# Prompt rounds of a hybrid encoder's second attention: maxima and exponentials in pairs, scores earlier, values last

## The chip, the cores and the metric

One core of a Trainium2 chip runs the whole inference step. The metric is device time in microseconds (us), the median of the runs shown. The profile is of one execution. TensorE (PE; PEld is its weight load), VectorE (DVE), ScalarE (ACT), GpSimd (POOL) and SyncE (SP, the DMA queue) run in parallel. Each takes its own instructions in order and waits for the others at semaphores.

## The reference

A trunk of two layers, one prompt of 1024 tokens and one sample of 64 new tokens with 2048 cached. Layer 0 has a sliding-window attention beside RWKV-7 time mixing. Layer 1, the odd one, has two attentions whose outputs go into one projection; each layer ends in an MLP. What matters here is layer 1's attentions:

```python
# mixer C, differential: 4 heads, two maps m for each
s = jnp.einsum('bqhmd,bshmd->bhmqs', qb, k) * HEAD_DIM ** -0.5 - slopes * dist
p = softmax(where(allowed, s, -inf))
o = einsum('bhqs,bshe->bqhe', p[:, :, 0] - lam * p[:, :, 1], v)
# mixer D: 8 query heads on 2 key heads; an index selects 256 keys for each query
index = einsum('bqhs,bqh->bqs', relu(q_idx . k_idx), w)
top_val, top_idx = lax.top_k(index, n_sel)
p = softmax(s of the selected keys); o = p @ v of the selected keys
```

The kernel doesn't gather in D. It computes scores of all keys and adds a penalty to those not selected.

## The kernel before, in words

The stage changed is `odd_attention`. The prompt's 1024 queries are eight tiles of 128; tile n attends to 128 x (n+1) keys. A unit is a tile and a mixer: C0 is tile 0 of mixer C. Each unit has four rounds i: in C a round is a head with its two maps, in D a pair of query heads, one for each key head. In either case a round has two halves h = 0, 1.

A round does, for each half: `load_queries` (ScalarE: queries and slopes), `scores` (TensorE, both halves in one call: keys by queries in PSUM, then distances, for D from 384 keys on the penalties, and the diagonal's corner), `maximum` (VectorE), `exponentials` (ScalarE: exp with the sum), `turn_group` (TensorE turns the probabilities, four tiles to a PSUM bank, two banks in turn), `move_group` (ScalarE moves them from PSUM to SBUF), `value_group` (TensorE: probabilities by values). Then `normalise` (VectorE) scales both halves' results. After the fourth round `turn_outputs` (TensorE) and `move_outputs` (ScalarE) put the unit's outputs back as rows.

Scores of a half have 1024 columns of PSUM, with no second buffer: the next scores wait for the exponentials of these. Values have one bank, so the values of a round wait for `normalise` of the round before. The probabilities have one buffer too.

The units stand in four runs: C0 D0 C1 D1 C2 D2, C3 D3 C4 D4, C5 D5 C6 C7, and D6 D7; then come the sample's units. Before each run the index values of a later tile are computed, and VectorE finds their 256th largest in 32 steps (`sel.step`, L562, L581, L582) spread over the run's rounds: 768, 896, 1024 and 2112 columns wide. After the run it makes the penalties of that tile (`make_penalty`).

The order on each engine is written by hand, with `body` of a round called by `each_round`. Before the change:

- TensorE, for each half: wait for its exponential, turn it; in half 1 the next round's scores; then the half's values.
- ScalarE, for each half: load the next queries, move the half's turned probabilities; after half 0's moves the exponential of half 1; after half 1's the exponential of half 0 of the next round.
- VectorE: maximum of half 1, all selection steps but one, maximum of half 0 of the next round, normalise, the last step.

SyncE waits for the last values of C7, then loads cache rows for the sample.

Of the kernel before, what the change touches and what calls it, by code (L numbers as in the profile page):

```python
# [2094 lines left out]
def odd_attention(m):  # L2095
# [191 lines left out]
    def groups_of(t, h):  # L2287
        return [(t.ahead + t.f.units.index(h) * len(t.groups) + j, a, z) for j, (a, z) in enumerate(t.groups)]
# [32 lines left out]
    def unit_tensor(pe, t, i, h, after):  # L2321
# [18 lines left out]
        if t.load and i + 2 < 4:  # L2340
            turn_cache_tensor(pe, (i + 2) % 2, 16 * (i // 2 + 4 - 2 * (i % 2)), cache_place(t, i + 2))

    def take_wait(i, n):

        if not isinstance(i, int):
            nc.scalar.activation(m.om[:, n:n + 1], m.om[:, n:n + 1], ACT.Copy)
# [42 lines left out]
    def maximum(dve, t, i, h):  # L2389
        r = i + t.round  # L2390
        dve.wait_ge(t.f.P[h].sem, t.f.P[h].done(r, "scores"))
        nc.vector.tensor_reduce(low[:, h:h + 1], m.ps[:, h * 1024:h * 1024 + t.nk], AX.X, ALU.max, negate=True)\  # L2392
            .then_inc(*t.f.V[h].step("low"))
# [55 lines left out]
    def move_outputs(act, t):  # L2449
        act.wait_ge(rows_made, t.number + 1)  # L2450
        src = heads4(bank(m, TURN_BANK))[:, :, 0:t.n]
        nc.scalar.activation(p[:, t.qtile:t.qtile + 4, t.cols], src, ACT.Copy).then_inc(rows_turned, 1)
# [89 lines left out]
    runs.append(("cache", [sample_d]))  # L2542
    sample_index = made

    def each_round(engine, run, body):

        for n, t in enumerate(run):
            for i in range(3):
                body(t, i, (t, i + 1))
            body(t, 3, (run[n + 1], 0) if n + 1 < len(run) else None)  # L2550
            yield t

    with nc.Block() as block:

        @block.tensor
        def _(pe):
            for before, run in runs:
                if before == "cache":
                    turn_cache_tensor(pe, 0, 80, cache_d[2])
                    pe.wait_ge(fresh, cache_d[1] + 1)  # L2560
                elif before:
                    if before.sample:
                        turn_cache_tensor(pe, 0, 32, cache_index[2])
                        pe.wait_ge(fresh, 1)
                    index_tensor(pe, before)
                if run[0].load:
                    turn_cache_tensor(pe, 0, 48, cache_place(run[0], 0))
                scores(pe, run[0], 0)
                if run[0].load:
                    turn_cache_tensor(pe, 1, 16, cache_place(run[0], 1))  # L2570

                def body(t, i, after):
                    for h in t.f.units:
                        unit_tensor(pe, t, i, h, after)

                for t in each_round(pe, run, body):
                    turn_outputs(pe, t)

        @block.scalar
        def _(act):  # L2580
            for before, run in runs:
                if before == "cache":
                    turn_cache_scalar(act, None, 0, cache_d[2], "D")
                elif before:
                    if before.sample:
                        act.wait_ge(selected, before.number)
                        turn_cache_scalar(act, None, 0, cache_index[2], "I")
                    index_scalar(act, before)
                if run[0].load:
                    turn_cache_scalar(act, 0, 0, cache_place(run[0], 0), "C")  # L2590
                for h in run[0].f.units:
                    load_queries(act, run[0], 0, h)
                if run[0].load:
                    turn_cache_scalar(act, 1, 1, cache_place(run[0], 1), "C")
                exponentials(act, run[0], 0, 0)

                def body(t, i, after):
                    for h in t.f.units:
                        if after:
                            load_queries(act, *after, h)  # L2600
                        groups = groups_of(t, h)
                        early = groups[:4] if t.sample else groups
                        for g in early:
                            move_group(act, t, i, h, *g)
                        if t.sample and after:
                            exponentials(act, *after, 0)
                        for g in groups[len(early):]:
                            move_group(act, t, i, h, *g)
                        if h + 1 in t.f.units:
                            exponentials(act, t, i, h + 1)  # L2610
                    if t.load and i + 2 < 4:
                        turn_cache_scalar(act, i + 2, i % 2, cache_place(t, i + 2), "C")
                    if after and not t.sample:
                        exponentials(act, *after, 0)

                for t in each_round(act, run, body):
                    move_outputs(act, t)

        @block.vector
        def _(dve):  # L2620
            for before, run in runs:
                if before and before != "cache":
                    if before.previous:
                        sel.make_penalty(dve, before.previous)
                    index_vector(dve, before)
                elif before == "cache":
                    sel.make_penalty(dve, sample_index)
                maximum(dve, run[0], 0, 0)

                def body(t, i, after):  # L2630


                    steps = range(STEPS * (t.turn + i) // t.turns, STEPS * (t.turn + i + 1) // t.turns) if t.topk else ()
                    early = steps[:-1] if len(t.f.units) > 1 else steps[:2]
                    for h in t.f.units[1:]:
                        maximum(dve, t, i, h)
                    if t.sample and after:
                        maximum(dve, *after, 0)
                    for n in early:
                        sel.step(dve, t.topk, n)  # L2640
                    if after and not t.sample:
                        maximum(dve, *after, 0)
                    normalise(dve, t, i)
                    for n in steps[len(early):]:
                        sel.step(dve, t.topk, n)

                for t in each_round(dve, run, body):
                    pass

        @block.sync  # L2650
        def _(sp):
            ck = io["cache_c_k"][0, 0].rearrange("(t p) h m d -> p t (h m d)", p=128)
            cv = io["cache_c_v"][0, 0].rearrange("(t p) h e -> p t (h e)", p=128)
            f, g = prompt_family, sample_family
            last_c = [t for _, run in runs for t in run if t.kind == "C" and not t.sample][-1]

            def load_rows(i):
                sp.dma_start(cache_rows[i % 2], ck[:, :, i * 128:i * 128 + 128]).then_inc(rows_loaded[i % 2], 16)

            def load_values(i):  # L2660
                sp.dma_start(v_s[i % 2][:, 0:NPT, :], cv[:, :, i * 128:i * 128 + 128]).then_inc(v_loaded[i % 2], 16)

            sp.wait_ge(f.O[1].sem, f.O[1].rounds(last_c.round + 4))
            ki = io["cache_d_kidx"][0, 0].rearrange("(t p) d -> p t d", p=128)
            for h in range(2):
                sp.dma_start(cache_rows[0][:, :, 64 * h:64 * h + 64], ki).then_inc(rows_loaded[0], 16)
            load_values(0)
            load_rows(1)
            load_values(1)

            sp.wait_ge(index_made, sample_index.base + len(sample_index.pieces))
            load_rows(0)
            for i in (2, 3):
                sp.wait_ge(g.P[0].sem, i - 1)
                load_rows(i)
                sp.wait_ge(g.O[0].sem, i - 1)
                load_values(i)
            sp.wait_ge(g.P[0].sem, 3)
            sp.dma_start(cache_rows[0], io["cache_d_k"][0, 0].rearrange("(t p) g d -> p t (g d)", p=128))\
              .then_inc(rows_loaded[0], 16)  # L2680
            sp.wait_ge(g.O[0].sem, 3)
            sp.dma_start(v_s[0][:, 0:NPT, :], io["cache_d_v"][0, 0].rearrange("(t p) g d -> p t (g d)", p=128))\
              .then_inc(v_loaded[0], 16)
            sp.wait_ge(g.O[0].sem, 4)
            sp.dma_start(second, io["x_kept"]).then_inc(x_back, 16)
            sp.wait_ge(x_back, 16)
# [203 lines left out]
```

## Time and profile before

| | us |
|---|---|
| median of 3 runs | 3983.22 (3982.46 to 3984.05) |
| the profiled execution | 3975.94 |
| its span | 3974.2 |
| TensorE busy | 3473.4 (87%) |
| VectorE busy | 1890.9 (48%) |
| ScalarE busy | 880.6 (22%) |

The shares are over the whole span. The stage changed is some 0.6 ms of it, with shares of its own; its stretches are what to read. Times in the rows are us from the start of the span.

### The profile page before, as it was taken

The numbers are of one execution on the slowest core, as the hardware profiler recorded it, in microseconds if no ns is written. First come the engines' busy times: TensorE is split into PE (matmuls) and PEld (weight loads), VectorE is DVE, ScalarE is ACT, GpSimd is POOL, SyncE is SP. The second block draws the span as 40 slices with busy tenths as digits, with TensorE's granted clock in tenths as the row PEclk, the third lists the DMA queues.
The fourth block names the chain that finished last, engine by engine and source line by source line (L and its number), as shares of the span: only waits on it lengthen the run. The fifth ranks groups of instructions, "written<-read, shape, count | busy, mean of one in ns | idle before, by whom it ended". The sixth has DMA issues, their size and how long they took to land. (4 is left out here: it accounts for less than half of the span.)

```text
span 3974.2 us, 61265 instructions
## 1 busy us (share of the span) xinstructions
PE 3473.4 (87%) x26583; PEld 3172.9 (80%) x26603; DVE 1890.9 (48%) x3157; ACT 880.6 (22%) x1654; POOL 109.8 (3%) x51
## 2 busy tenths in 40 slices
PE   8978589878999999998997777778867899999996
PEld 8977279858999999998895445555646799999996
DVE  3415866535423232344686466569436522322245
ACT  1016311120301010102102444544431210101011
POOL 0020000002000000020000000000001100000001
PEclk9989589979999999999997688998888899999998
DMA  3110000021111111112121000010211111111111
GB/s 108 48 49 12 6 4 4 6 73 38 38 43 43 48 44 43 43 43 83 44 55 46 0 1 1 1 43 11 61 49 43 32 43 46 45 43 43 44 48 45
DMA packets 245985, 151.04 MB, mean 38 GB/s; under 512 B 33829, under 2 KB 240186, under 8 KB 244954
## 3 DMA queue, kind: packets, MB, share of 16 engines
q1 hardware_dynamic: 244760, 146.92, 12.5%
q8 instruction: 216, 3.54, 0.4%
q14 instruction: 47, 0.39, 0.0%
q10 hardware_dynamic: 962, 0.20, 0.0%
HBM read 127.08 MB, written 19.79 MB: 37 GB/s over the span
## 5 line engine op out<-in xcount | busy, mean ns | idle before, releaser
L241 PE MATMUL psum<-rounded,rounded 128*128 128x364 f32 x13464 | 2277.6, 331 | 62.0 <-DVE rounded L322 30.8
L241 PEld LDWEIGHTS psum<-rounded,rounded 128*128 128x128 f32 x13464 | 2256.7, 189 | 78.2 <-issue 61.0
L953 ACT ACTIVATE arena<-psum 128x1092 f32<-128x1092 f32 x64 | 69.4, 1084 | 1194.3 <-PE psum L241 1194.3
L967 DVE CAST rounded<-arena 128x1092 fp32r<-128x1092 f32 x64 | 46.7, 730 | 529.4 <-ACT arena L956 529.4
L227 DVE TENSOR_TENSOR rounded<-arena,rounded 128x1024 fp32r<-128x1024 f32 x187 | 276.7, 1480 | 6.5
L1754 PE MATMUL psum<-arena 64*64 64x64 f32 x8160 | 256.7, 220 | 23.9 <-POOL arena L1938 12.5
L1754 PEld LDWEIGHTS psum<-arena 64*64 64x64 f32 x8160 | 246.1, 136 | 35.4 <-DVE arena L1891 18.4
L562 DVE TENSOR_SCALAR_CACHE_REDUCE arena<-arena 128x384 f16<-128x384 f32 (+6 forms) x231 | 265.3, 1148 | 3.0
L2317 PE MATMUL psum<-arena 128*128 128x128 f32 (+2 forms) x1424 | 222.1, 306 | 49.4 <-ACT arena L2384 48.9
L2317 PEld LDWEIGHTS psum<-arena 128*128 128x128 f32 (+1 forms) x1424 | 198.0, 215 | 74.0 <-issue 39.5
L980 DVE TENSOR_TENSOR arena<-arena,psum 128x1092 f32<-128x1092 f32 x48 | 62.1, 1293 | 369.2 <-PE psum L241 369.2
L2392 DVE TENSOR_REDUCE arena<-psum 128x1 f32<-128x128 f32 (+8 forms) x136 | 115.5, 852 | 234.2 <-PE psum L2284 164.5
L225 DVE CAST rounded<-arena 128x1024 fp32r<-128x1024 f32 x187 | 128.5, 687 | 185.9 <-PE psum L241 175.5
L2301 PE MATMUL psum<-arena 128*128 128x128 f32 (+1 forms) x712 | 132.3, 318 | 81.8 <-ACT arena L2375 80.5
L2301 PEld LDWEIGHTS psum<-arena 128*128 128x128 f32 (+1 forms) x712 | 92.6, 161 | 101.2 <-ACT arena L2375 98.7
L2375 ACT ACTIVATE arena<-psum,arena 128x128 f32<-128x128 f32 (+8 forms) x136 | 110.9, 816 | 278.8 <-DVE arena L2392 278.4
L2275 PE MATMUL psum<-arena 64*128 64x512 f32 (+5 forms) x464 | 139.6, 642 | 29.5 <-DVE arena L599 13.0
L2275 PEld LDWEIGHTS psum<-arena 64*128 64x128 f32 (+1 forms) x464 | 59.3, 236 | 86.8 <-issue 84.1
L2384 ACT ACTIVATE arena<-psum 128x512 f32<-128x512 f32 (+3 forms) x240 | 108.4, 480 | 81.8 <-PE psum L2301 80.0
L352 ACT ACTIVATE arena<-arena 128x1092 f32<-128x1092 f32 x32 | 35.8, 1120 | 357.5 <-DVE arena L861 182.9
L1585 PE MATMUL psum<-arena 64*128 64x364 f32 (+1 forms) x96 | 53.2, 746 | 51.7 <-ACT arena L1614 18.8
L363 POOL TENSOR_TENSOR arena<-arena 128x1092 f32<-128x1092 f32 x28 | 82.1, 2931 | 259.3 <-ACT arena L352 259.3
(248 smaller groups left out, 2556.0 us busy)
## 6 DMA issues: line engine op xcount, KB each, us to landing
arena<-in_w_ff_up SPq DMA_DIRECT2D x128, 256.0 KB, 3.2
arena<-in_w_ff_down SPq DMA_DIRECT2D x128, 256.0 KB, 3.0
arena<-in_w_in_odd SPq DMA_DIRECT2D x44, 256.0 KB, 3.2
arena<-in_w_in_even SPq DMA_DIRECT2D x40, 256.0 KB, 3.4
arena<-x_kept SPq DMA_DIRECT2D x2, 4368.0 KB, 13.3
x_kept<-x_joined SPq DMA_DIRECT2D x1, 4368.0 KB, 12.4
x_kept<-arena SPq DMA_DIRECT2D x1, 4368.0 KB, 12.5
arena<-in_x_prompt SPq DMA_DIRECT2D x8, 512.0 KB, 6.9
```

Source lines behind the costliest of these rows:

```text
L225: nc.vector.tensor_copy(rounded(m, high), low).then_inc(self.weights_high, 1)
L227: nc.vector.tensor_tensor(rounded(m, low), low, rounded(m, high), ALU.subtract).then_inc(self.weights_split, 1)
L241: last = nc.tensor.matmul(m.ps[:, out:out + TB], rounded(m, w)[:, k, :], rounded(m, x(k))[:, b * TB:(b + 1) * TB], start=(k == 0 and n == ...
L363: nc.gpsimd.tensor_tensor(m.square_sum, m.square_sum, m.squares_of[:, u % 2, :], ALU.add)\
L562: self.after(dve, self.nc.vector.tensor_scalar(t.ranks, t.index, than, 0.0, op, ALU.add, accum_out=self.counted))
L1754: last = nc.tensor.matmul(out[o:o + 64, h, :], tile(lhsT, t)[o:o + 64, h, :], tile(rhs, t)[o:o + 64, h, :], start=(i == 0), stop=(i == len ...
L2275: nc.tensor.matmul(out(h, b, n), lhsT, keys[rows, b:b + n], start=True, stop=False)
L2301: last = nc.tensor.transpose(bank(m, bank_of(t, local, i))[0:k, (kt - a) * 128:(kt - a) * 128 + 128], probs_of(t, i)[:, h * TP + kt * 128: ...
L2317: last = nc.tensor.matmul(bank(m, OUT_BANK)[:, at:at + width], pt[0:k, h * 8 + kt, :], v, start=(kt == 0), stop=(kt == t.groups[-1][1] - 1))
L2375: nc.scalar.activation(probs_of(t, i)[:, h * TP:h * TP + t.nk], m.ps[:, h * 1024:h * 1024 + t.nk], ACT.Exp, bias=low[:, h:h + 1], accum_ou ...
L2384: last = nc.scalar.activation(pt[:, h * 8 + a:h * 8 + full, :], src[:, 0:full - a, :], ACT.Copy)
L2392: nc.vector.tensor_reduce(low[:, h:h + 1], m.ps[:, h * 1024:h * 1024 + t.nk], AX.X, ALU.max, negate=True)\
```

## The change

The prompt runs leave the common loop and have three functions of their own. The sample's units stay as they were. `rounds_of` lists all rounds of a run with the one before and the one after.

- TensorE: turn half 0; when exponential 1 is there too, the next round's scores; turn half 1; then both halves' values. `turn_outputs` of a unit comes after round 0 of the next unit, or at the end of the run.
- ScalarE: both query loads of the next round; the moves of half 1 of the round before; `move_outputs` of the unit before, in round 1; both exponentials; the moves of half 0.
- VectorE: both maxima; all selection steps of the round but the last; normalise of the round before; the last step. The last round's normalise ends the run.

```diff
+    def prompt_tensor(pe, run):
+        ended = None
+        for t, i, _, after in rounds_of(run):
+            r = i + t.round
+            for h in t.f.units:
+                pe.wait_ge(t.f.E[h].sem, t.f.E[h].done(r, "exp"))
+                for g in groups_of(t, h):
+                    turn_group(pe, t, i, h, *g)
+                if h == 0 and after:
+                    pe.wait_ge(t.f.E[1].sem, t.f.E[1].done(r, "exp"))
+                    scores(pe, *after)
+            if r:
+                pe.wait_ge(t.f.N.sem, t.f.N.rounds(r))
+            for h in t.f.units:
+                for g in groups_of(t, h):
+                    last = value_group(pe, t, i, h, *g)
+                last.then_inc(*t.f.O[h].step("out"))
+            if ended:
+                turn_outputs(pe, ended)
+            ended = t if i == 3 else None
+        turn_outputs(pe, ended)
+
+    def prompt_scalar(act, run):
+        ended = None
+        for t, i, before, after in rounds_of(run):
+            if after:
+                for h in t.f.units:
+                    load_queries(act, *after, h)
+            if before:
+                for g in groups_of(before[0], 1):
+                    move_group(act, *before, 1, *g)
+            if ended and i == 1:
+                move_outputs(act, ended)
+                ended = None
+            for h in t.f.units:
+                exponentials(act, t, i, h)
+            for g in groups_of(t, 0):
+                move_group(act, t, i, 0, *g)
+            if i == 3:
+                ended = t
+        for g in groups_of(t, 1):
+            move_group(act, t, i, 1, *g)
+        move_outputs(act, t)
+
+    def prompt_vector(dve, run):
+        for t, i, before, _ in rounds_of(run):
+            for h in t.f.units:
+                maximum(dve, t, i, h)
+            steps = range(STEPS * (t.turn + i) // t.turns, STEPS * (t.turn + i + 1) // t.turns) if t.topk else ()
+            for n in steps[:-1]:
+                sel.step(dve, t.topk, n)
+            if before:
+                normalise(dve, *before)
+            for n in steps[-1:]:
+                sel.step(dve, t.topk, n)
+        normalise(dve, t, i)
...
                 scores(pe, run[0], 0)
+                if not run[0].sample:
+                    prompt_tensor(pe, run)
+                    continue
...
                     load_queries(act, run[0], 0, h)
+                if not run[0].sample:
+                    prompt_scalar(act, run)
+                    continue
...
+                if not run[0].sample:
+                    prompt_vector(dve, run)
+                    continue
                 maximum(dve, run[0], 0, 0)
```

## Rows read from the trace of the kernel before

**Rows 1.** Windows of the four runs: length, busy us (count) by engine, clock, DMA.

```profile
2155.00:2307.40 152.40, 105.35 (x482) 69.30 (x481) 79.13 (x267) 70.49 (x230) 0.00 (x0) 0.65 0.00 1
2341.15:2466.71 125.56, 93.62 (x593) 64.59 (x597) 77.56 (x211) 62.91 (x163) 0.00 (x0) 0.93 0.00 1
2504.14:2653.46 149.32, 119.80 (x820) 88.67 (x823) 91.49 (x212) 78.14 (x177) 0.00 (x0) 0.98 0.00 1
2711.88:2813.22 101.34, 86.31 (x424) 65.01 (x430) 96.64 (x155) 39.66 (x81) 0.00 (x0) 0.72 0.00 1
```

**Rows 2.** Waits, 2140 to 2660 us: who for whom, total, times, longest.

```profile
ACT arena L2375 <- DVE arena L2392: 195.1, 98, 4.9
DVE arena L2392 <- PE psum L2284: 161.7, 56, 5.4
```

**Rows 3.** Timeline of a round of C6: start, length, engine, line, idle before.

```profile
2582.55 1.09 DVE L2392 TENSOR_REDUCE arena<-psum 128x1 f32<-128x896 f32 x1 [2.96 <-PE psum L2284]
...
2583.68 1.01 ACT L2375 ACTIVATE arena<-psum,arena 128x896 f32<-128x896 f32 x1 [2.79 <-DVE arena L2392]
...
2584.61 0.35 DVE L2422 TENSOR_SCALAR arena<-psum,arena 128x128 f32<-128x128 f32 x1 [0.64 <-PE psum L2317]
...
2584.83 0.98 PE L2301 MATMUL psum<-arena 128*128 128x128 f32 x7 [0.33 <-ACT arena L2375]
...
2585.26 1.27 DVE L562 TENSOR_SCALAR_CACHE_REDUCE arena<-arena 128x1024 f16<-128x1024 f32 x1
...
2587.02 1.09 DVE L2392 TENSOR_REDUCE arena<-psum 128x1 f32<-128x896 f32 x1
...
2588.14 1.01 ACT L2375 ACTIVATE arena<-psum,arena 128x896 f32<-128x896 f32 x1 [1.64 <-DVE arena L2392]
...
2590.21 1.77 PE L2275 MATMUL psum<-arena 64*128 64x512 f32 x8
...
2592.63 1.09 DVE L2392 TENSOR_REDUCE arena<-psum 128x1 f32<-128x896 f32 x1 [2.88 <-PE psum L2284]
...
2592.79 1.78 PE L2317 MATMUL psum<-arena 128*128 128x128 f32 x14
```

**Rows 4.** Windows of units: C0, C1, C2, three rounds of D2, C6.

```profile
2155.00:2179.78 24.78, 14.85 (x62) 9.68 (x61) 13.38 (x49) 10.66 (x41) 0.00 (x0) 0.50 0.00 1
2204.06:2233.26 29.20, 21.97 (x86) 14.32 (x85) 13.87 (x47) 12.75 (x41) 0.00 (x0) 0.50 0.00 1
2262.75:2289.77 27.02, 17.46 (x114) 11.51 (x113) 16.25 (x50) 14.13 (x41) 0.00 (x0) 1.00 0.00 1
2289.77:2307.40 17.63, 11.32 (x73) 7.69 (x71) 9.91 (x35) 8.66 (x25) 0.00 (x0) 0.96 0.00 1
2583.56:2625.01 41.45, 33.62 (x235) 24.63 (x234) 25.65 (x57) 22.31 (x49) 0.00 (x0) 1.00 0.00 1
```

**Rows 5.** ScalarE by line and form, 2140 to 2830: busy us, mean ns, idle.

```profile
L2359 ACT ACTIVATE arena<-arena 64x128 f32<-64x128 f32 x128 | 38.6, 302 | 1.6
...
L2367 ACT ACTIVATE arena<-arena 128x128 f16<-128x128 f32 x64 | 25.3, 395 | 0.4
...
L2384 ACT ACTIVATE arena<-psum 128x384 f32<-128x384 f32 x32 | 15.5, 485 | 3.7 <-PE psum L2301 3.1
...
L2375 ACT ACTIVATE arena<-psum,arena 128x384 f32<-128x384 f32 x16 | 9.3, 579 | 22.3 <-DVE arena L2392 22.3
```

**Rows 6.** Timeline of TensorE, the first and last matmul of C2's scores.

```profile
2274.18 0.92 PE L2275 MATMUL psum<-arena 64*128 64x384 f32 x4 [0.29 <-ACT arena L2361]
...
2275.42 0.22 PE L2284 MATMUL psum<-arena 128*128 128x128 bf16 x1
```

**Rows 7.** Timeline of VectorE at the end of D7.

```profile
2810.32 2.41 DVE L562 TENSOR_SCALAR_CACHE_REDUCE arena<-arena 128x2112 f16<-128x2112 f32 x1
...
2813.22 0.17 DVE L2404 RECIPROCAL arena<-arena 128x2 f32<-128x2 f32 x1
...
2826.86 2.36 DVE L2392 TENSOR_REDUCE arena<-psum 128x1 f32<-128x2112 f32 x1 [10.06 <-PE psum L2279]
```

More of the change, by code:

```diff
@@ L2543, in odd_attention, with rounds_of @@
     sample_index = made
+    def rounds_of(run):
+        at = [(t, i) for t in run for i in range(4)]
+        return [(t, i, at[n - 1] if n else None, at[n + 1] if n + 1 < len(at) else None) for n, (t, i) in enumerate(at)]
     def each_round(engine, run, body):
```

## The prediction

> **What bounds the kernel now.** I read the engine times by stretch first. The windows run from the first to the last reciprocal of each of the four prompt runs [rows 1]: 152.40, 125.56, 149.32 and 101.34 us, 528.6 us of the span. In the first three TensorE is busy for 105.35, 93.62 and 119.80 us and VectorE for 79.13, 77.56 and 91.49: no engine is full, so a chain of waits sets the pace. The fourth is another case: VectorE is busy 96.64 of 101.34 us, because the search for the largest 256 of 2112 index values runs beside only eight rounds. There VectorE is the bound.
>
> The list of waits names the chain [rows 2]: ScalarE's exponential waits 195.1 us in total for the maximum, and the maximum 161.7 us for the scores. One round of C6 in order of time shows how [rows 3]. The maximum of half 0 starts at 2582.55, and that of the next round at 2592.63: a period of 10.08 us. In between come exponential 0 at 2583.68, its turning at 2584.83, then, after normalising and one selection step, maximum 1 only at 2587.02, exponential 1 at 2588.14 and the next scores at 2590.21. VectorE puts 3.4 us of other work between the two maxima of one round (2583.64 to 2587.02), and everything after exponential 1 is behind it. TensorE is busy 33.62 of 41.45 us of C6 [rows 4], so 8.41 us of each 10.36 on average.
>
> **The change part by part.** No arithmetic is added or taken away: each round still has two maxima, two exponentials, two turnings, two sets of moves, the scores and the values. No DMA moves with a round. SyncE's queue waits once, for the values of the last round of C7, which stay ahead of the output turning, so its cache loads leave with the shorter run.
>
> The two maxima stand side by side, so the 3.4 us between them leave the chain. By VectorE the new chain from the end of one scores to the next is two maxima (1.09 us each), exponential 1 with its handoff (1.01 + 0.14) and the scores (2590.21 to 2592.79, 2.58 us): 5.9 us for C6 [rows 3]. By ScalarE's queue it is two query loads, the moves, two exponentials, then scores (priced below). TensorE's own 8.41 us are longer than either. So TensorE becomes the pace in the larger tiles, and a round costs its busy time plus what it still waits.
>
> *Runs 1 to 3.* Windows 152.40 + 125.56 + 149.32 = 427.28 us; TensorE busy 105.35 + 93.62 + 119.80 = 318.77 us. All the idle time is 108.5 us [rows 1]. From it two things come off.
>
> First, units where ScalarE's chain is longer than TensorE's sum. Both query loads now stand ahead of everything in a round and wait for the scores just made; then come the second half's moves of the round before, and then both exponentials. Per head a load is 0.302 + 0.395, so 1.40 us for two; the move of three tiles is 0.485 and an exponential of 384 is 0.579 [rows 5]. C2's scores run from 2274.18 to 2275.64, 1.46 us [rows 6]; D2's have a penalty matmul more in each half, an estimate 1.8. The chain is 1.40 + 0.49 + 2 x 0.58 + 0.14 + 1.46 = 4.65 us in C2 and 4.99 in D2, against TensorE's 17.46/4 = 4.37 and, over three rounds, 11.32/3 = 3.77 [rows 4]. That keeps back 4 x 0.28 + 3 x 1.22 = 4.8 us. C0 to D1 have their TensorE work at a clock of 0.50 and are bound by it about equally; larger tiles have shorter chains than sums (C6: 1.40 + about 1.1 for seven tiles' moves + 2.02 + 0.14 + 2.58 = 7.2, under 8.41). I take 5.5 with something for C0 and D0.
>
> Second, the handoff. TensorE now has its values while ScalarE works on the next exponentials, so most handoffs are covered, but not all. The turning starts 0.14 us after the exponential ends (2583.68 + 1.01 = 2584.69, start 2584.83 [rows 3]). No row shows the new order's waits, so I bound them: nothing below, if every handoff is covered; above, about 0.14 at each of the four new meeting points of a round (exponential 0, exponential 1, moves 0, moves 1), 0.56. The windows hold 23 + 19 + 15 = 57 rounds: 0 to 32 us. I take one handoff, since three of the four have other TensorE work in front: 57 x 0.14 = 8.0 us.
>
> Saved in runs 1 to 3: 108.5 - 5.5 - 8.0 = 95.0 us.
>
> *What the moved steps hold up.* The normalising of round r now stands in VectorE's queue behind the maxima of r+1 and most of the selection steps, and in front of the last step; values of r+1 wait for it. For C6, counted from the end of the scores: maxima to 2.2, a step to about 4.0; the values, after the second turning (0.98) and at 1.78 us a half, end at about 4.6. VectorE waits some 0.6, scales the values (2584.61 to 2585.26, 0.65) and does a step (2585.26 to 2587.02, 1.76), done at 7.0, before the next scores end at 8.4 [rows 3]. Its sum is 25.65/4 = 6.41 [rows 4]. So covered, with 1.4 us to spare; without that cover each round would pay the shortfall. The turning of a unit's outputs, which stood right behind its normalising, goes one round later; ScalarE moves them in the round after. Nothing in the run reads them, except the reuse of the buffer two units on.
>
> *Run 4.* VectorE is busy 96.64 of 101.34 us. Its order changes, not its sum, so I take no gain. At the end there is a loss: the last normalising of D7 was ahead of the last selection step and is now behind it. The step takes 2810.32 to 2813.22, 2.90 us [rows 7]. Behind the normalising stand the output turning, the sample's cache turning and its scores; VectorE then sits idle 10.06 us until the sample's first maximum at 2826.86. So TensorE's path decides there: +2.9 us. Bounds: -4.7, if all of VectorE's gaps go; +6.5, if the last values also come late.
>
> *Ends of runs 1 to 3.* There the same exchange is good or nothing: VectorE, with the penalty mask next, does its last step while it waits for values. It is worth nothing to a step each, some 5 us in all; I take nothing.
>
> Sum: -95.0 + 2.9 = -92.1 us. The profiled execution took 3975.94 us (span 3974.2), 7.3 below the median of the runs, 3983.22. Against its own time the sum gives 3883.8; I subtract the same from the median: **3891 us**.
>
> **The clock.** In run 1 the granted clock is 0.65, and C0 and C1 stand at 0.50 (1.2 GHz) although TensorE is busy 14.85 of 24.78 and 21.97 of 29.20 us; C2, busy a smaller share, 17.46 of 27.02, is at 1.00 (2.4 GHz) [rows 1, 4]. So a mean share does not tell which level is granted, and I keep each unit's clock as it is.
>
> The Trainium skill ("TensorE: Matmul & The Clock Gate", Part 1: The HAM clock gate) says that the throttled clock is the default and that sustained activity releases it. By that, C0 to D1 with TensorE nearly full would go to 2.4 GHz and the sum would be nearer -109; the trace agrees only as far as C2 did rise, and C1 at three quarters busy did not.
>
> **The rivals.**
> (a) The clock of run 1 rises. With TensorE's work about halved, ScalarE's chain is the pace: C1 some 3.9 us (1.40 for the loads, moves and exponentials some 1.3, a little under the 1.64 of 384 columns, handoff 0.14, scores about 1.1, estimated under C2's 1.46) instead of 21.97/4 = 5.5, C0 some 3.3 instead of 14.85/4 and a little; the D units alike. Over C0 to D1 that is 16 to 19 us more: 3873 us. For it: TensorE would have almost no idle time there. Against it: once up, the share of busy time falls to what C0 has now. Chance 0.18.
> (b) VectorE's queue takes the pace. The normalising waits for the values with a step and the next maxima behind it. If the values end 1.4 us later than worked out for C6, the cover is gone. Priced as the upper bound of handoffs, 0.56 us a round instead of 0.14, and a little more in units with two steps: 57 x 0.55 = 31 us less saved, 3922 us. For it: VectorE's sums are within 10% of TensorE's in C2 (16.25 against 17.46). Against it: C6's margin of 1.4 us. Chance 0.20.
> (c) The other side: runs 2 and 3 lose the clock. They have 213.4 us of TensorE work at 0.93 and 0.98. At 0.50 this would be some 1.9 times as long, 192 us more, so about 3983 + 100 = 4083 us. It decides where their mean clock falls under about 0.66. For it: run 4 has 0.72 though TensorE is busy 86.31 of 101.34. Against it: the change takes idle time out of just these runs. Chance 0.04.
> (d) The change does not act: exponential 1 or the scores still wait for something else of the same length, so within 0.2% of 3983. It would need another 1.7 us wait in each round, which I don't find. Chance 0.03.
> My forecast, TensorE's sum as the pace at the clocks of now, has 0.55.
>
> **The numbers.** 0.2%, about 8 us, is what a measurement of this kernel can tell from no change. Forecast, (a) and (b) lie far below: faster 0.93, the same 0.03, slower 0.04. The forecast alone spans 3870 to 3908 by its terms (handoffs 0 to 32 less 8, run 4 -4.7 to +6.5, ends 0 to -5). With (a) below and (b) above the range is 3862 to 3925.
>
> **What would show it.** Right: the two maxima of a round follow at once; C6's rounds last 8.2 to 8.9 us and C2's 4.6 to 5.0; TensorE's idle time in runs 1 to 3 falls from 108 us to some 15; run 4 keeps its length or gets up to 4 us longer. Wrong: normalising waits over 1 us a round for values with TensorE idle at the same time (b); a granted clock of run 1 well over 0.65 (a) or of runs 2 and 3 well under 0.9 (c); rounds of C6 near 10 us (d). The most doubtful term is the handoff, and after it the clock of run 1.

## The result and the profile after

The changed kernel takes 3847.26 us, median of 4 runs (3846.09 to 3848.96), beside 3982.84 for the kernel before on the same chip: a ratio of 0.966, 95% interval 0.9643 to 0.9676, 135.6 us less. The forecast was 3891 us, range 3862 to 3925: the direction was right, the gain half as large again as forecast, and the time lies below the range. The profiled execution took 3848.96 us, with a span 127.0 us shorter than before; the execution profiled before was 7.3 us under its median, so it is the 127.0 us that the windows below have to account for. The experiments ran on several chips: the kernel before took 3983.96 us beside the first four, 3984.79 beside the next four and 3978.60 beside the last. Each ratio is to the time beside it.

The page of the kernel after, span and busy time by engine:

```profile
span 3847.2 us, 61244 instructions
PE 3414.6 (89%) x26584; PEld 3143.5 (82%) x26603; DVE 1889.8 (49%) x3157; ACT 870.5 (23%) x1654; POOL 108.7 (3%) x51
```

VectorE does the same work as before; TensorE is busy 58.8 us less, with the same number of instructions but for one record. Where this comes from is seen in the windows of the kernel after that answer to [rows 1], from the first to the last reciprocal of each run:

```profile
2152.97:2258.99 106.02, 84.81 (x489) 59.15 (x489) 77.16 (x262) 68.48 (x232) 0.00 (x0) 0.77 0.00 1
2285.26:2371.94 86.68, 79.76 (x587) 59.35 (x591) 75.45 (x206) 58.06 (x158) 0.00 (x0) 0.98 0.00 1
2407.60:2519.35 111.75, 106.15 (x805) 83.14 (x809) 88.98 (x206) 72.82 (x172) 0.00 (x0) 1.00 0.00 1
2587.84:2678.63 90.79, 71.14 (x373) 51.45 (x379) 87.33 (x141) 31.94 (x66) 0.00 (x0) 0.77 0.00 1
```

Runs 1 to 3 went from 427.28 to 106.02 + 86.68 + 111.75 = 304.45 us, so 122.8 saved where 95.0 were forecast. TensorE's busy time fell from 318.77 to 270.72 and its idle time from 108.5 to 33.7. Run 4 can't be read so, since its first normalise now stands behind the next round's selection steps too, about a round later. From a run's first maximum to the next run's first, index stage included, the windows after are these:

```profile
2149.45:2277.49 128.04, 100.72 (x545) 67.10 (x544) 96.73 (x304) 80.85 (x263) 0.00 (x0) 0.78 0.00 1
2277.49:2397.46 119.97, 104.90 (x682) 73.44 (x686) 101.95 (x256) 75.62 (x197) 0.00 (x0) 0.93 0.00 1
2397.46:2562.43 164.97, 145.63 (x969) 106.49 (x973) 122.42 (x264) 95.67 (x224) 0.00 (x0) 0.95 0.13 33
2562.43:2696.38 133.95, 102.94 (x526) 72.96 (x531) 112.87 (x180) 47.34 (x103) 0.00 (x0) 0.76 0.00 1
```

and the same stretches before:

```profile
2150.77:2331.68 180.91, 126.85 (x544) 80.95 (x544) 98.33 (x304) 83.30 (x262) 0.00 (x0) 0.64 0.00 1
2331.68:2494.07 162.39, 122.32 (x682) 80.33 (x686) 101.76 (x256) 78.17 (x196) 0.00 (x0) 0.87 0.00 1
2494.07:2698.87 204.80, 159.14 (x969) 111.90 (x973) 122.42 (x265) 99.10 (x223) 0.00 (x0) 0.93 0.11 26
2698.87:2826.86 127.99, 106.31 (x526) 78.26 (x532) 112.71 (x181) 48.96 (x103) 0.00 (x0) 0.75 0.00 1
```

Runs 1 to 3 with their index stages gained 135.1 us, run 4 lost 6.0. The rest of the span is 2 us longer.

A steady round of C6 after the change, in order of time, answers to [rows 3]:

```profile
2470.30 2.09 DVE L2452 TENSOR_REDUCE arena<-psum 128x1 f32<-128x896 f32 x2 [3.04 <-PE psum L2284]
...
2470.47 0.93 PE L2301 MATMUL psum<-arena 128*128 128x128 f32 x7
...
2471.24 3.29 PE L2317 MATMUL psum<-arena 128*128 128x128 f32 x28
2471.49 0.96 ACT L2444 ACTIVATE arena<-psum 128x512 f32<-128x512 f32 x2
...
2472.33 1.01 ACT L2435 ACTIVATE arena<-psum,arena 128x896 f32<-128x896 f32 x1
...
2473.32 1.02 ACT L2435 ACTIVATE arena<-psum,arena 128x896 f32<-128x896 f32 x1
...
2474.37 0.93 PE L2301 MATMUL psum<-arena 128*128 128x128 f32 x7
...
2475.22 1.77 PE L2275 MATMUL psum<-arena 64*128 64x512 f32 x8
...
2477.64 2.09 DVE L2452 TENSOR_REDUCE arena<-psum 128x1 f32<-128x896 f32 x2 [0.63 <-PE psum L2284]
```

The maxima stand together, the period is 7.34 us, and TensorE's lines have no idle time in brackets: both halves' values run as one stretch of 3.29 us, and the next turning follows at once. TensorE is the pace, as forecast, but at 7.34 us, where the forecast's terms give 8.41 + 0.14 = 8.55 and it named 8.2 to 8.9. The values start at 2471.24, 0.16 us before the turning in front of them ends (2470.47 + 0.93): groups that follow without a wait overlap. C2's four rounds take 19.05 us (3.85 to 6.05), 4.76 on average, inside the 4.6 to 5.0 that were named.

### The profile page after: what moved, and what is told of

It is laid out like the page before. It is cut to its first block and busy times, and to the rows that moved or that the text cites. A ratio compares the mean times of both kernels' runs of the same rounds, so it can differ in the third digit from the quotient of the medians.

```text
span 3847.2 us, 61244 instructions
## 1 busy us (share of the span) xinstructions
PE 3414.6 (89%) x26584; PEld 3143.5 (82%) x26603; DVE 1889.8 (49%) x3157; ACT 870.5 (23%) x1654; POOL 108.7 (3%) x51
## 5 line engine op out<-in xcount | busy, mean ns | idle before, releaser
L241 PE MATMUL psum<-rounded,rounded 128*128 128x364 f32 x13464 | 2280.3, 331 | 62.8 <-DVE rounded L322 31.3
L2317 PE MATMUL psum<-arena 128*128 128x128 f32 (+2 forms) x1424 | 201.1, 292 | 37.7 <-ACT arena L2444 20.9
L2317 PEld LDWEIGHTS psum<-arena 128*128 128x128 f32 (+1 forms) x1424 | 184.7, 205 | 49.6 <-ACT arena L2444 28.5
L2301 PE MATMUL psum<-arena 128*128 128x128 f32 (+1 forms) x712 | 118.3, 295 | 44.4 <-ACT arena L2435 42.8
L2301 PEld LDWEIGHTS psum<-arena 128*128 128x128 f32 (+1 forms) x712 | 85.9, 151 | 56.0 <-ACT arena L2435 49.0
L2275 PEld LDWEIGHTS psum<-arena 64*128 64x128 f32 (+1 forms) x464 | 56.2, 226 | 80.1 <-issue 67.5
L1585 PEld LDWEIGHTS psum<-arena 64*128 64x128 f32 (+1 forms) x96 | 25.9, 296 | 78.5 <-ACT arena L1614 22.8
```

The source lines that it names most:

```text
L241: last = nc.tensor.matmul(m.ps[:, out:out + TB], rounded(m, w)[:, k, :], rounded(m, x(k))[:, b * TB:(b + 1) * TB], start=(k == 0 and n == ...
L1585: last = nc.tensor.matmul(m.ps[:, at:at + TB], lhsT, src[:, b * TB:(b + 1) * TB], start=True, stop=True)
L2275: nc.tensor.matmul(out(h, b, n), lhsT, keys[rows, b:b + n], start=True, stop=False)
L2301: last = nc.tensor.transpose(bank(m, bank_of(t, local, i))[0:k, (kt - a) * 128:(kt - a) * 128 + 128], probs_of(t, i)[:, h * TP + kt * 128: ...
L2317: last = nc.tensor.matmul(bank(m, OUT_BANK)[:, at:at + width], pt[0:k, h * 8 + kt, :], v, start=(kt == 0), stop=(kt == t.groups[-1][1] - 1))
```

## The experiments

Three things had to be told apart: which part of the change acts; why the gain went beyond the forecast (theory A: TensorE's groups stand back to back and its busy time itself shrinks; theory B: its clock rose); and what the change still wastes.

**Maxima side by side, alone.** The kernel before, with VectorE's order alone changed:

```diff
-                maximum(dve, run[0], 0, 0)
+                for h in run[0].f.units:
+                    maximum(dve, run[0], 0, h)
...
-                    for h in t.f.units[1:]:
-                        maximum(dve, t, i, h)
...
                     if after and not t.sample:
-                        maximum(dve, *after, 0)
+                        for h in after[0].f.units:
+                            maximum(dve, *after, h)
                     normalise(dve, t, i)
```

> The kernel before with one edit: both maxima of a round side by side; TensorE and ScalarE keep their old order. Exponential 1 then waits for the moves of half 0 alone; in C6 it waited 1.64 us longer, for the maximum. Theory A (the gain beyond the forecast is TensorE groups standing back to back, so that its busy time itself shrinks): this edit joins no groups, so only the wait goes, about 1.6 us in each of the 56 rounds of runs 1 to 3, some 3890 to 3900, with TensorE busy in run 3 still about 118 us. Theory B (the gain beyond the forecast is TensorE's clock): the shorter rounds lift run 1's clock from 0.65 here too, to 0.75 or more, and the time is 3875 or less.

Measured: 3905.21 us, ratio 0.9801 (0.9785 to 0.9818), so 79 us less, a little under A's gain and far from B's 3875. In run 3, from first to last reciprocal, TensorE is busy 113.77 us at clock 1.00, not still the 118 that A expected. Run 1's clock, index stage included, is 0.70, between the 0.64 before and the 0.78 after. A round of C6 lasts 8.63 us:

```profile
2518.66:2527.29 8.63, 7.84 (x58) 5.90 (x57) 6.32 (x15) 5.24 (x12) 0.00 (x0) 1.00 0.01 3
```

TensorE's busy time fell in it too, from 8.06 to 7.84. One premise of mine was wrong: the edit does join a pair of groups, since the second turning, no longer late, follows half 0's values without a wait:

```profile
2522.37 1.80 PE L2317 MATMUL psum<-arena 128*128 128x128 f32 x14 [0.45 <-ACT arena L2384]
2524.01 0.93 PE L2301 MATMUL psum<-arena 128*128 128x128 f32 x7
```

**Maxima apart.** The changed kernel with that part alone undone:

```diff
-            for h in t.f.units:
-                maximum(dve, t, i, h)
+            maximum(dve, t, i, 0)
...
             if before:
                 normalise(dve, *before)
+            maximum(dve, t, i, 1)
```

> The changed kernel with one edit undone: the second maximum stands behind the selection steps but the last and behind normalise. Exponential 1 is then late by a step and a normalise: C6's chain is 1.1 + 1.8 + 1.0 + 1.1 + 1.15 + 2.6 = 8.7 us instead of the 7.34 measured. If the maxima carry the change: some 3915 to 3930. If the order on TensorE carries it: under 3880. Theory A: TensorE's busy time in run 3 stays near 106 us, for its groups stay joined. Theory B: its clock in run 1 falls back to about 0.65 and its busy time grows with it.

Measured: 3980.15 us, ratio 0.9987 (0.9977 to 0.9997): nearly the whole gain is gone, more than I expected. From first maximum to first maximum, runs 1 to 3 take 514.8 us, 33 less than before, and run 4 takes 161.90, 34 more, for its second maximum is behind three steps of 2.9 us. In runs 1 to 3, with one or two steps a round, this puts the two maxima no further apart than in the kernel before; in run 4 it does, for there only one step stood between them before. So the 34 us are this variant's own, and the new order on TensorE and ScalarE, without the maxima, is worth 33 us in runs 1 to 3. Theory B's sentence came true: run 1's clock, index stage included, fell back to 0.68 from 0.78, and TensorE's busy time there rose from 100.72 to 113.62 us. Theory A's came true only where the clock is equal: run 3 has clock 0.88 instead of 0.95 and 160.68 us busy instead of 145.63, but a round of C6 at clock 1.00 is busy 7.41 us, near the 7.34 of the changed kernel, though it lasts 9.68. Run 1, then that round:

```profile
2147.94:2308.84 160.90, 113.62 (x544) 75.85 (x544) 96.65 (x305) 80.67 (x263) 0.00 (x0) 0.68 0.00 1
```

```profile
2552.92:2562.60 9.68, 7.41 (x58) 5.79 (x57) 6.32 (x15) 5.13 (x13) 0.00 (x0) 1.00 0.00 0
```

**Scores late.** The changed kernel, with the next scores behind the second turning:

```diff
-                if h == 0 and after:
-                    pe.wait_ge(t.f.E[1].sem, t.f.E[1].done(r, "exp"))
+                if h == 1 and after:
                     scores(pe, *after)
```

> The changed kernel with one edit undone: the next scores behind the second turning instead of in front of it. Then the maxima begin later by a turning (0.93 us in C6), and in tiles of more than four key tiles the second turning waits for the banks of the first. If TensorE is the pace (its sum in C6 is 7.3 us), only the bank waits show: 0 to 0.6 us a round, 3850 to 3870. If the chain scores, maxima, exponential is the pace, each round is about 0.5 to 1 us longer: 3875 to 3900. Theories A and B expect the same here.

Measured: 3887.99 us, ratio 0.976 (0.9743 to 0.9776), 41 us slower than the changed kernel. A steady round of C6 lasts 8.17 us, with TensorE busy 7.72. The time is the one that I expected of the chain, but the trace shows the other mechanism, the bank waits, at a higher price: the second turning waits for half 0's moves, and the round is longer by that 0.45 us and by 0.38 us of busy time.

```profile
2511.41 0.95 PE L2301 MATMUL psum<-arena 128*128 128x128 f32 x7 [0.45 <-ACT arena L2443]
```

C3, whose halves need one bank each, keeps its last three rounds at 5.56 us in both kernels. Of the 43.6 us that runs 1 to 3 are longer in these two traces, 31.3 lie in C4 to C7, the units with more than four key tiles; where the other 12.3 come from was not followed up. So the place of the scores is worth some 40 us, most of it where the second turning needs banks that the first still holds.

**Values split.** The changed kernel, with half 0's values in front of the second turning:

```diff
                     scores(pe, *after)
-            if r:
-                pe.wait_ge(t.f.N.sem, t.f.N.rounds(r))
-            for h in t.f.units:
+                if h == 0 and r:
+                    pe.wait_ge(t.f.N.sem, t.f.N.rounds(r))
                 for g in groups_of(t, h):
                     last = value_group(pe, t, i, h, *g)
```

> The changed kernel with one edit undone: the values of half 0 stand in front of the second turning, those of half 1 behind it. The values of half 1 then wait for loads of queries and moves with nothing in front of them: 0.6 to 1.2 us a round, some 3880 to 3905. Theory A: TensorE's busy time in run 3 rises by some 0.2 to 0.3 us a round over the 106.15 us of the changed kernel, for one group more starts alone. Theory B: it rises only where the granted clock falls.

Measured: 3878.53 us, ratio 0.9729 (0.9713 to 0.9745), 31 us slower than the changed kernel (its runs spread from 3872.09 to 3885.46). The same round of C6, at clock 1.00 in each: before, after, scores late, values split.

```profile
2582.55:2592.63 10.08, 8.06 (x58) 5.93 (x57) 6.32 (x14) 5.35 (x12) 0.00 (x0) 1.00 0.01 2
```

```profile
2470.30:2477.64 7.34, 7.34 (x58) 5.79 (x57) 6.31 (x14) 5.13 (x13) 0.00 (x0) 1.00 0.00 0
```

```profile
2506.55:2514.72 8.17, 7.72 (x58) 5.90 (x57) 6.31 (x15) 5.13 (x13) 0.00 (x0) 1.00 0.00 0
```

```profile
2499.15:2507.16 8.01, 7.65 (x58) 5.86 (x57) 6.31 (x14) 5.24 (x13) 0.00 (x0) 1.00 0.00 0
```

The same 58 matmul records take 8.06 us of busy time before, 7.84 with the maxima alone, 7.72 with the scores late, 7.65 with the values split and 7.34 in the changed kernel; three, two, one, one and no groups of TensorE start after a wait. It is not the length of the waits: with the maxima apart one wait lasts 2.27 us, and the busy time is 7.41. At an equal clock theory A holds, though a wait has no fixed price. One group set apart costs 0.31 us in this round, at the upper end of what A expected; over run 3's window the split costs more, 112.68 us busy against 106.15, 0.44 a round, at clock 0.99.

**Filler matmuls.** The kernel before, in its old order, kept busy in C0 to D1:

```diff
         r = i + t.round
+        if not t.sample and t.nk <= 256 and (1, 4)[h]:
+            for _ in range((1, 4)[h]):
+                nc.tensor.matmul(bank(m, 1)[:, 0:128], m.c("ident"), m.c("ident"), start=True, stop=True)
         pe.wait_ge(t.f.E[h].sem, t.f.E[h].done(r, "exp"))
```

> The kernel before, its order untouched, with five matmuls more in each round of C0 to D1: one in front of TensorE's wait for exponential 0 and four in front of that for exponential 1, where it idles now (products of the identity, into a PSUM bank that these units don't use, read by nobody). They are to raise the clock without moving anything. If the clock of C0 to D1 rises to 2.4 GHz: theory B (the clock gave what went beyond the forecast) expects 15 to 30 us less than before, C1's rounds from 7.1 to about 5.6 us. Theory A (joined groups gave it) expects at most 10 us less, for the chain of waits sets the old pace. If the clock stays at 1.2 GHz, the fillers cost 0 to 10 us and nothing is decided.

Measured: 3973.59 us, ratio 0.9974 (0.9961 to 0.9987). The clock rose to 0.78 in C0 and D0 and 1.00 in C1 and D1:

```profile
2146.10:2191.52 45.42, 33.95 (x196) 26.50 (x195) 22.64 (x84) 20.73 (x81) 0.00 (x0) 0.78 0.00 1
2191.52:2238.60 47.08, 34.73 (x248) 25.77 (x247) 27.51 (x93) 24.78 (x82) 0.00 (x0) 1.00 0.00 1
```

The same stretches before:

```profile
2150.77:2196.41 45.64, 28.25 (x115) 18.17 (x115) 22.65 (x84) 20.88 (x81) 0.00 (x0) 0.50 0.00 1
2196.41:2253.68 57.27, 43.84 (x167) 28.40 (x166) 27.52 (x94) 25.49 (x82) 0.00 (x0) 0.50 0.00 1
```

C0 and D0 keep their time; C1 and D1 go from 57.27 to 47.08, C1's middle rounds to 5.85. So in the old order the higher clock gave 10 us in these four units, net of the fillers' own time: theory A's limit, short of theory B's 15 to 30. Behind them the same trace loses most of it again: run 2, from first maximum to first maximum, takes 169.52 us instead of 162.39, at a clock of 0.83 instead of 0.87. Why the clock fell there was not found, so the median of the whole kernel, 11 us under the one beside it, can't price the clock. The clock is a part of the surplus, since it rose in the changed kernel too; how large a part there, no run shows by itself.

**Outputs late.** The changed kernel, with ScalarE's move of the last unit's outputs behind the exponentials:

```diff
-            if ended and i == 1:
-                move_outputs(act, ended)
-                ended = None
             for h in t.f.units:
                 exponentials(act, t, i, h)
             for g in groups_of(t, 0):
                 move_group(act, t, i, 0, *g)
+            if ended and i == 1:
+                move_outputs(act, ended)
+                ended = None
```

> The changed kernel with one edit more: in a unit's second round ScalarE moves the outputs of the unit before behind this round's exponentials and moves, instead of in front of them. In the changed kernel that round of C6 lasts 9.75 us against 7.34 and 7.61 of the next two, and ScalarE waits 2.56 us in it for the turned outputs with the exponentials behind. If that wait is the cause, the second rounds of the eleven later units of runs 1 to 3 fall to the length of the third: some 18 to 22 us, 3826 to 3831. Rival: the round is long because TensorE turns the outputs in it (0.6 us at 2.4 GHz); then at most 5 us are gained.

Measured: 3823.97 us, ratio 0.9597 (0.9581 to 0.9613), 23.3 us less than the changed kernel, a little more than expected. In the traces the second rounds of the eleven later units are 20.9 us shorter in total, inside the 18 to 22. The second round of C6 in the changed kernel:

```profile
2464.62 0.60 PE L2505 MATMUL psum<-arena 128*128 128x128 f32 x4
...
2465.25 0.60 ACT L2512 ACTIVATE arena<-psum 128x512 f32<-128x512 f32 x1 [2.56 <-PE psum L2505]
...
2465.75 1.00 ACT L2435 ACTIVATE arena<-psum,arena 128x896 f32<-128x896 f32 x1
...
2466.89 0.98 PE L2301 MATMUL psum<-arena 128*128 128x128 f32 x7 [1.68 <-ACT arena L2435]
```

ScalarE waits 2.56 us for the turned outputs, both exponentials stand behind that wait, and TensorE idles 1.68 us for the first of them. With the edit that round falls from 9.74 to 7.78 us; the next is 7.34 in both:

```profile
2440.20:2447.98 7.78, 7.78 (x62) 6.23 (x61) 6.31 (x15) 5.62 (x14) 0.00 (x0) 1.00 0.01 3
2447.98:2455.32 7.34, 7.34 (x58) 5.79 (x57) 6.32 (x15) 5.13 (x13) 0.00 (x0) 1.00 0.00 0
```

The rival, that the turning itself is what the round costs, can account for no more than the 0.44 us left over.

**Run 4 by the old loop.** The condition of the three new branches becomes `not run[0].sample and len(run) > 2`.

> The changed kernel with run 4 (D6, D7) by the old loop, runs 1 to 3 by the new. Run 4 became 6 us longer with the change. If that is the last round's values waiting for a normalise that stands behind three selection steps, the old order gives back 5 to 7 us: 3840 to 3843. If the 6 us come from what run 3 leaves behind, the time stays at 3847.

Measured: 3840.19 us, ratio 0.9638 (0.9622 to 0.9654), 7.1 us less than the changed kernel; run 4, from its first maximum to the sample's, takes 127.20 us again. The end of D7 in the changed kernel shows why:

```profile
2675.55 0.48 DVE L2476 TENSOR_SCALAR arena<-psum,arena 128x64 f32<-128x64 f32 x2
2675.94 2.40 DVE L562 TENSOR_SCALAR_CACHE_REDUCE arena<-arena 128x2112 f16<-128x2112 f32 x1
2676.08 7.09 PE L2317 MATMUL psum<-arena 128*128 128x64 f32 x32 [5.63 <-DVE arena L2476]
...
2683.27 0.47 DVE L2476 TENSOR_SCALAR arena<-psum,arena 128x64 f32<-128x64 f32 x2 [4.15 <-PE psum L2317]
```

TensorE waits 5.63 us for the normalise of the round before, which stands behind three selection steps; the values then take 7.09 us, and VectorE waits 4.15 us for them.

**Both edits.** Outputs late in runs 1 to 3, and run 4 by the old loop.

> Both edits: outputs moved late in runs 1 to 3, run 4 by the old loop. The two act at different places, so their gains add: 18 to 22 and 5 to 7 us off the changed kernel, 3819 to 3824. Less, if run 4's cost was hidden under something that the first edit shortens.

Measured: 3818.21 us, ratio 0.9586 (0.957 to 0.9602), 29.1 us less than the changed kernel; the two alone gave 23.3 + 7.1. They add, within the noise.

**Moves between the loads.** On top of both:

```diff
             if after:
-                for h in t.f.units:
-                    load_queries(act, *after, h)
+                load_queries(act, *after, 0)
             if before:
                 for g in groups_of(before[0], 1):
                     move_group(act, *before, 1, *g)
+            if after:
+                load_queries(act, *after, 1)
```

> The kernel with outputs late and run 4 by the old loop (3818.2 us), and one edit more: ScalarE's moves of the round before stand between the two query loads, so that the values of half 1 are released a load (0.7 us) sooner. In run 1 TensorE waits 14.4 us in total in front of values for moves, 20 times. If ScalarE's queue is the pace of the small units of run 1, the values come sooner but the exponentials, behind the same sum of work, don't: the time stays within 4 us of 3818. If TensorE is the pace there too, most of the 14 us go: 3804 to 3809. In runs 2 and 3, where TensorE has no idle time between switches, neither expects a change.

Measured: 3810.11 us, ratio 0.9578 (0.9565 to 0.9591), the lowest ratio here, but its interval and the last one's (0.957 to 0.9602) overlap. The time is 8.1 us under the last, on a chip where the kernel before is 6.2 us faster; by the ratios the edit gives 3 us, inside the first expectation. The two traces agree on a gain in run 1: from its first maximum to run 2's it takes 113.71 us instead of 118.37, 4.7 less, with each of its six units shorter; runs 2 and 3, where no change was expected, are 3.1 us shorter too. The waits of run 1 in the last kernel, then in this one: who for whom, total, times, longest.

```profile
PE psum L2317 <- ACT arena L2444: 14.4, 20, 0.9
...
PE psum L2301 <- ACT arena L2435: 2.7, 3, 1.6
```

```profile
PE psum L2301 <- ACT arena L2436: 9.6, 18, 1.6
...
PE psum L2317 <- ACT arena L2445: 0.5, 3, 0.2
```

TensorE's wait for moves in front of its values fell by 13.9 us, and a wait of the turnings for exponentials rose by 6.9 in its place. So ScalarE's queue sets much of the pace of the small units, with some slack that the edit won.

## Why the prediction was wrong

**What held.** The chain was named rightly: VectorE's work between the two maxima. That part alone is worth 79 of the 135.6 us, and the rest without it 33 us in runs 1 to 3 (4 over the whole kernel, with what the variant adds to run 4). The two parts don't simply add: in runs 1 to 3, from first maximum to first maximum, the maxima alone save 67 us, the rest alone 33, both together 135, so some 34 us come only from both. TensorE became the pace of the larger tiles, and ScalarE's queue much of that of the small ones. The normalise between the steps held up next to nothing in runs 2 and 3 (TensorE waits for one 0.6 and 0.9 us, each time before the last outputs of the run): in C6 VectorE reaches its sum of 6.31 us inside 7.34.

**The step that failed** is "a round costs its busy time plus what it still waits", with TensorE's busy time of the old order as the floor. Three sizes went wrong.

First, busy time is no constant of the work. I took 318.77 us in runs 1 to 3; it is 270.72, 48 us less. At an equal clock a round of C6 goes from 8.06 to 7.34 us with the same 58 records. The Trainium skill ("Trainium Kernel Development and Optimization", Performance Expectations) calls matmul busy time a bad metric for how close a kernel is to roofline, because matmuls are pipelined, and weight-load busy time a good one. The trace agrees about the first, for the busy time of the same matmuls moved by a tenth. Weight loads are busy 5.93 and 5.79 us in those two rounds, hardly changed, but they don't make a floor for the round either, at 7.34 us.

Second, the clock. I left it as it was in the forecast and gave its rise in run 1 a chance of 0.18 as rival (a). It came in part: 0.65 to 0.77 in run 1, and 0.93 to 0.98 in run 2. C0 and D0 stayed at 0.50, C1 and D1 had 0.77:

```profile
2149.45:2181.39 31.94, 23.93 (x113) 16.63 (x113) 23.56 (x87) 20.19 (x81) 0.00 (x0) 0.50 0.00 1
2181.39:2219.39 38.00, 30.20 (x170) 21.12 (x168) 27.05 (x93) 24.49 (x84) 0.00 (x0) 0.77 0.00 1
```

How the 48 us split between joined groups and clock was not settled. At an equal clock the joining gives about 0.7 us a round in C5 and C6, and it acts at the low clock too: C0 and D0, at 0.50 before and after, fell from 28.25 to 23.93 us busy. An estimate from these windows gives joining the larger part: 0.7 us in each of the 30 rounds of runs 2 and 3 make 21 of the 27.5 us there, and C0 and D0's 15% of the 43.84 us of C1 and D1 make 6.7 of the 13.6 there. What the clock gave in the new order stays open.

Third, the idle time left is 33.7 us, not 13.5. I took one handoff in each round, of which nearly none is left in the large tiles, and wrote of the late outputs that "Nothing in the run reads them, except the reuse of the buffer two units on". True of the data, but not of the queue: both exponentials stand behind `move_outputs`. I had put this at nothing; taking it off the path gave 23.3 us. With the outputs late the windows of runs 1 to 3 are these:

```profile
2151.93:2247.12 95.19, 78.65 (x490) 56.22 (x489) 77.05 (x263) 67.96 (x231) 0.00 (x0) 0.81 0.01 1
2273.39:2353.95 80.56, 77.64 (x580) 58.40 (x581) 75.43 (x205) 58.35 (x156) 0.00 (x0) 1.00 0.01 1
2389.30:2495.14 105.84, 105.29 (x806) 83.19 (x808) 88.98 (x206) 72.83 (x173) 0.00 (x0) 1.00 0.00 1
```

Their idle time is 20.0 us instead of 33.7, and TensorE's busy time is another 9.1 lower. Of the 20.0, 16.5 lie in run 1, where I had 5.5 for ScalarE's chain and 3.2 for handoffs: too little.

Together: 48 us more gained than forecast and 20 us less, 28 in the windows. Another 12 lie at the ends of runs 1 to 3, where I took nothing; run 4 and the rest of the span take back 5. That is 35 of the 43.5 us between 92.1 and 135.6, and the rest is that the profiled executions differ by 127.0 and the medians by 135.6. I also counted 57 rounds in the windows; run 2 has four units, so there are 53, which changes the handoffs by 0.6 us. And the upper end of the forecast alone, 3908, doesn't follow from its terms: 24 and 3.6 us above 3891 make 3919, still inside the range.

**Run 4** cost 6.0 us where I took 2.9. I counted the step in front of the last normalise (D6 is 3.0 us longer), and not that the last values wait for the normalise before it, which is late for the same reason (D7 is 3.0 us longer too). The upper bound of 6.5 held.

**The rivals.** (b), VectorE's queue, didn't come in runs 1 to 3; it did in run 4. (c) came the other way: TensorE's idle time fell and the clocks of runs 2 and 3 rose, from 0.93 to 0.98 and from 0.98 to 1.00. My range added up terms that could shift, but held the largest of them, TensorE's sum, fixed.

## What to carry to other kernels

Where an engine that pipelines its work is to become the pace, don't take its busy time of a broken-up order for a floor: look for a stretch in the trace where the same groups stand back to back, and price from that. When a step is put off, look at each queue that it now stands in and ask what is behind its wait; an instruction whose result nobody needs soon can still hold back all that follows it. A new order that is good where one engine has slack can be bad where it has none: take it by stage, as the old loop for run 4 shows.

## What the runs showed of the hardware

The order of the same 58 matmul records changed their busy time by a tenth (8.06 to 7.34 us) at an equal clock. And the mean share of busy time did not decide TensorE's clock: C0 and D0 stayed at 1.2 GHz with 23.93 of 31.94 us busy after the change (75%), while with the fillers C1 and D1 stood at 2.4 GHz with 34.73 of 47.08 (74%).
